# Reordering vector and scalar work in the last gate and around the second block's norm

## The diff under test

In the last gate, ScalarE's list and VectorE's list are put in another order. VectorE's `gate_root(6)` moves ahead of `gate_add(5)`. ScalarE's sigmoid of product 6 moves ahead of `gate_square(4)` and `gate_square(5)`, so that it stands ahead of three of them (4, 5 and 6). Around the second block's norm, the low half of weight block `B_V2 + 1` moves from inside `add_normed`, after its step 1, to a place ahead of it. Nothing is computed otherwise.

```diff
@@ scalar_engine, last gate
                 e.activation(x, x, ACT.Sigmoid).then_inc(s_gg, 1)
                 if m == 0:
                     hi_to(B_GP + 8)
-                for n in {3: (0,), 4: (1, 2), 5: (3, 4, 5), 6: (6,)}.get(m, ()):
+                for n in {3: (0,), 4: (1, 2), 5: (3,), 6: (4, 5, 6)}.get(m, ()):
                     gate_square(n)
@@ vector_engine, second block's norm
-            lo_to(B_V2 + 1)
-            add_normed(1, FD, COL_G3, rb[:, 1, 0:S], 4, NM, L, N_IN2, COL_GMIX, a2h, a2l, {1: B_V2 + 2, 3: B_V2 + 3, 6: B_V2 + 4})
+            lo_to(B_V2 + 2)
+            add_normed(1, FD, COL_G3, rb[:, 1, 0:S], 4, NM, L, N_IN2, COL_GMIX, a2h, a2l, {3: B_V2 + 3, 6: B_V2 + 4})
@@ vector_engine, last gate
             for m in range(8):
                 gate_root(m)
                 if m in (0, 2):
                     lo_to(B_GP + (7 if m == 0 else 8))
-                for n in {2: (0,), 3: (1,), 4: (2, 3), 5: (4, 5), 6: (6,), 7: (7,)}.get(m, ()):
+                for n in {2: (0,), 3: (1,), 4: (2, 3), 5: (4,), 6: (5, 6), 7: (7,)}.get(m, ()):
                     gate_add(n)
```

## The computation

```python
# end of the first block
ffn = (jax.nn.gelu(u_gate, approximate=True) * u_val) @ w_down[layer]
h = h + rms_norm(ffn, norm_gains[layer, 3])
...
# start of the second block
h = rms_norm_2(x, g_mix[i])
proj = h @ w_in[i]
...
# end of the second block
x = x + jnp.square(jax.nn.relu(h2 @ w_ff1[i])) @ w_ff2[i]
gate_p = jax.nn.sigmoid(rms_norm_2(x, g_ple[i]) @ w_ple_gate[i])
x = x + gate_p * (p[i] @ w_ple[i])
...
return rms_norm_2(x, g_final)
```

## Baseline

| | |
|---|---|
| median of 3 | 913.38 us (912.55 to 914.41) |
| the profiled execution, its own time | 912.92 us |
| its span | 911.7 us |
| busy, TensorE / VectorE / ScalarE / GpSimd | 99% / 75% / 52% / 7% |
| granted TensorE clock, mean | 0.997 |
| chain that ended last | PE 95%, DVE 2%, ACT 1%, DMA 1% |

### One profiled run, no edit

One profiled execution on the slowest core, in us unless ns is written; L12 is line 12 of the kernel. 1 busy time (PEld: TensorE's weight loads), 2 busy tenths in 40 slices (PEclk: granted clock), 3 DMA queues, 4 the chain that ended last, 5 costly groups with the idle time before them and its releaser, 6 DMA issues.

```text
span 911.7 us, 17845 instructions
## 1 busy us (share of the span) xinstructions
PE 902.5 (99%) x7210; PEld 870.9 (96%) x7210; DVE 682.3 (75%) x1206; ACT 478.1 (52%) x844; POOL 59.7 (7%) x123
## 2 busy tenths in 40 slices
PE   9999999999999999999999999999999999999997
PEld 7899989999999999997999989999999999999997
DVE  8775666778888878889799877786767666666686
ACT  5366354555655545566465744554335544444466
POOL 6023000120000000000000000000102000000001
PEclk9999999999999999999999999999999999999998
DMA  8543443545556656555654363656556666666651
GB/s 320 180 157 116 140 135 117 176 142 181 162 177 195 185 173 198 184 183 161 195 152 124 115 205 118 186 184 175 185 150 188 206 185 185 185 186 185 187 160 48
DMA packets 42689, 154.72 MB, mean 170 GB/s; under 512 B 4720, under 2 KB 5232, under 8 KB 42480
## 3 DMA queue, kind: packets, MB, share of 16 engines
q1 hardware_dynamic: 42608, 153.59, 54.2%
HBM read 152.52 MB, written 1.05 MB: 168 GB/s over the span
## 4 chain that ended last, share of the span: by engine, by line
PE 95%; DVE 2%; ACT 1%; DMA 1%; issue 0%; SPq 0%
PE bank L272 94%; DMA raw<-in_wts 1%; DVE wl L1326 1%; DVE xc L1939 0%; DVE tmpb L1937 0%; DVE tmpb L1594 0%; DVE xc L1603 0%; DVE a2l L1334 0%; PE bank L452 0%; DVE va L1955 0%; ACT tmpb L1296 0%; PE bank L663 0%; DVE tmpb L1932 0%; ACT rb L874 0%; ACT wh L868 0%
## 5 line engine op out<-in xcount | busy, mean ns | idle before, releaser
L1326 DVE TENSOR_TENSOR wl<-raw,wh 128x1024 fp32r<-128x1024 f32 x284 | 351.4, 1246 | 94.6 <-ACT wh L868 92.6
L868 ACT ACTIVATE wh<-raw 128x1024 fp32r<-128x1024 f32 x248 | 259.2, 1053 | 159.1 <-PE bank L272 149.0
L272 PE MATMUL bank<-a2h,wh 128*128 128x256 f32 x896 | 253.8, 284 | 0.0
L272 PE MATMUL bank<-a2h,wl 128*128 128x256 f32 x896 | 250.5, 280 | 0.0
L272 PE MATMUL bank<-a2l,wh 128*128 128x256 f32 x896 | 248.5, 280 | 0.0
L272 PE MATMUL bank<-a1h,wh 128*128 128x258 f32 (+1 forms) x800 | 226.1, 284 | 0.7 <-issue 0.6
L272 PE MATMUL bank<-a1h,wl 128*128 128x258 f32 (+1 forms) x800 | 223.7, 281 | 0.0
L272 PE MATMUL bank<-a1l,wh 128*128 128x258 f32 (+1 forms) x800 | 220.2, 282 | 0.0
L272 PEld LDWEIGHTS bank<-a2h,wh 128*128 128x128 f32 x896 | 168.9, 188 | 3.0 <-issue 2.7
L272 PEld LDWEIGHTS bank<-a2h,wl 128*128 128x128 f32 x896 | 168.7, 188 | 0.0
L272 PEld LDWEIGHTS bank<-a2l,wh 128*128 128x128 f32 x896 | 167.7, 188 | 0.3
(11 more groups left out here) (245 smaller groups left out, 1008.3 us busy)
## 6 DMA issues: line engine op xcount, KB each, us to landing
raw<-in_wts SPq DMA_DIRECT2D x284, 512.0 KB, 3.8
csb<-in_cst SPq DMA_DIRECT2D x1, 1428.0 KB, 9.9
out<-va SPq DMA_DIRECT2D x2, 512.0 KB, 3.0
xc<-in_xT SPq DMA_DIRECT2D x1, 544.0 KB, 5.6
raw<-in_wts SPq DMA_DIRECT2D x2, 256.0 KB, 3.7
xc<-in_xT SPq DMA_DIRECT2D x1, 276.0 KB, 3.0
xc<-in_xT SPq DMA_DIRECT2D x1, 272.0 KB, 4.9
va<-in_pT SPq DMA_DIRECT2D x1, 256.0 KB, 3.9
```

The source lines that it names most:

```text
L272: return e.matmul(o, lhsT, rhs, start=start, stop=stop, skip_group_check=True)
L868: e.activation(wh[:, i % NHL, :], raw[:, i % NRAW, :], ACT.Copy).then_inc(s_hi, 1)
L1326: e.tensor_tensor(lo, src, hi.bitcast(F32), ALU.subtract).then_inc(s_lo, 1)
```

## On the chip

Change in run time: -0.18%.

The changed kernel takes 911.71 us (median of 17, 910.62 to 912.74) against 913.08 us (median of 17) for the kernel before: ratio 0.9982, 95% interval 0.9976 to 0.9988, that is 1.1 to 2.2 us less. The profiled execution took 911.43 us, with a span of 910.2 us.

A forecast was written before the change was run, and what follows sets the result against it. TensorE, with 95% of the chain of waits, was taken to set the time, so only its idle time counts: 1.0 us (norm) + 0.6 us (gate) = 1.6 us off 913.4, giving 911.8 us, range 911.0 to 913.2.

The forecast's parts named there:

- The norm's low half: Second block's norm: low half into VectorE's 0.95 us hole closes TensorE stalls of 0.34 and 0.48 us, about 1.0 us.
- It arrives at the end: From the first value products to the last gate TensorE shows no wait on another engine, so about 1.0 us arrives.
- The gate's ring: Last gate: sum, squares and sigmoid hold up VectorE's last product; reordered, about 1.2 us less up to its last square.
- The cap on it: Last gate: TensorE's transposes and token sums, idle 0.57 us before the last sums, cap the gain at about 0.6 us.
- The way to the other side: Norm and gate: longer overhang, later weights and a later last sigmoid behind three pairs of ACT work, giving 914.0 us.
- The rival that all of VectorE's 1.16 us arrives: Last gate, both orders alone: all of 1.2 us arrives, ratio 0.9987, norm worth next to nothing; no chance given.

## Afterwards

### Why the prediction was right

The forecast was 911.8 us in a range of 911.0 to 913.2; 911.71 us was measured, ratio 0.9982 (0.9976 to 0.9988). The main cause of the gain is that TensorE, which carries 95% of the chain, lost two sets of idle time: 1.04 us in the first value products behind the norm and 0.73 us in front of and in the last token sums. Their sum of 1.77 us lies within the 1.1 to 2.2 us of the interval. That the absolute time was met to 0.1 us is partly luck: the forecast took 1.6 us off a kernel before of 913.4 us, which measured 913.08 in the end, and the medians differ by 1.37 us.

- **The norm's low half: about 1.0 us.** The step was that a low half of weights (1.22 us on VectorE) fits into a hole of 0.95 us, that its overhang costs 0.1 us, and that two stalls of TensorE of 0.34 and 0.48 us, in which it waited for a low half of the new activation, close with small ones beside them, put at 0.25 us. The traces have an overhang of 0.10 us, both stalls closed, and the first set of value products at 11.29 instead of 12.43 us, that is 0.82 us of stalls and 0.32 us beside them. With this part alone the kernel had a ratio of 0.9988 (0.9979 to 0.9996), and the stage was 1.05 us shorter.
- **It arrives at the end.** The step rested on TensorE showing no wait on another engine from there to the last gate. From the second set of value products to the gate's transposes the kernel takes 475.76 us before and 475.79 after.
- **The gate's ring: 1.2 us less on VectorE.** The step was that, for products 5 to 7 of the gate, sum 5 (VectorE), square 5 and sigmoid 6 (ScalarE), sum 6 (VectorE), square 6 and sigmoid 7 (ScalarE) stand in one ring, a chain that goes back and forth between the two engines' lists and holds up VectorE's last square. The last square came 1.16 us sooner. Both orders are needed: with VectorE's alone the ratio was 1.0002 (0.9993 to 1.0011), with ScalarE's alone 1.0007 (0.9998 to 1.0017), as in each case the other engine still holds the ring shut.
- **The cap on it.** The step was that TensorE's row of transposes and token sums lets through only what it was idle, about 0.6 us. With four transposes left out (0.44 us of TensorE), the changed kernel lost 0.44 us from its end stage (3.59 to 3.15 us), and the kernel before lost none (4.32 us both times). The size was off: 0.73 us came through. The idle bracket of 0.57 us counts from the modelled end of the group before. By starts, the last of that group's four sums begins at 904.88 us and they follow each other every 0.11 us, so TensorE could have gone on at 904.99 and stood idle 0.70 us until 905.69. The other 0.03 us is in the last four sums: from their start to the logarithm it is 0.65 us behind the gap and 0.62 us when they run on without one (904.83 less 904.21).
- **What was not named.** Product 6 cost VectorE nothing where it now stands. It was moved under an add of GpSimd, and before the change VectorE's multiply of tile 5, which ran beside that add, took 0.97 us; the product reads PSUM and took 0.42 us there, the multiply behind it 0.63. By an estimate from these rows sum 5 would otherwise have come 0.34 us later; with VectorE's order alone up to 0.35 us of loss were expected, and none was measured. In the changed kernel the end would have absorbed such a delay, as the last square is ready 0.52 us before it is needed (next point), so this bears on the 1.16 us on VectorE and not on the 0.73 us that arrive.
- **The way to the other side** (a longer overhang and later release of weights, and the last sigmoid late behind three squares, 914.0 us) did not come: the first value product started 0.10 us later and no more, sigmoid 7 started at 901.90 us, 0.04 us behind the end of VectorE's product 7 and right behind the last copy, and the last square was ready at 903.69, 0.52 us before TensorE came to it at 904.21.

The rival that all of VectorE's 1.16 us arrives, and the norm gives next to nothing, falls with the two halves run apart: the norm's gives 1.05 us of its stage, the gate's 0.73.

With the gate's part alone the ratio was 0.9995 (0.9987 to 1.0004). That interval holds the 0.7 us of its trace as well as zero; the measured times by themselves do not prove this part, and the reading rests on the stage lengths in the traces and on the pair of runs with the transposes left out.

### What to carry to other kernels

Where one engine is 99% busy, look up its few idle brackets, and price a change by the idle time it closes, counted by starts where the ends are modelled (here 0.70 us, not 0.57), and not by how much sooner the feeding engine is done: here 1.16 us on VectorE were worth 0.73. In this kernel the ring through two in-order lists opened only when both were reordered; either one alone gave nothing. When effects are near 0.1% of the time, measure each stage from a mark inside its own trace, as the work ahead of it shifted by up to 1.7 us between traces.

### What the runs showed of the hardware

VectorE's instructions with both inputs in SBUF were stretched when they started while a GpSimd add of two SBUF operands ran: 0.97, 0.85 and 0.62 us before the change for multiplies and adds that otherwise take 0.42 to 0.43. In each case they ended about 0.3 us behind GpSimd's add (for instance 900.57 us, with the add's end at 900.28). One that had started first kept its time: VectorE's add at 899.26 us took 0.43, with GpSimd's add starting at 899.51. The instruction that takes one input from PSUM stayed at 0.41 and 0.42 us beside the same adds. This agrees with the Trainium skill, page "SBUF — State Buffer", section "Who interferes with whom": a VectorE instruction with two SBUF inputs contends with a GpSimd instruction that reads SBUF, and one with at most one SBUF input, outside the 2-port modes, doesn't. In this kernel VectorE's PSUM reader was worth putting under GpSimd's add: sum 5 came no later for it.

TensorE's granted clock fell from 1.00 to 0.50, that is from 2.4 to 1.2 GHz, near the end of each of these kernels, behind the last products, when TensorE had only transposes, token sums and then nothing to do. In the kernel before it fell after the logarithm had started (1.00 from 906.0 to 906.4 us, 0.91 from 906.4 to 907.0, 0.50 from 907.0). In the run with ScalarE's order alone it fell inside the last four token sums (1.00 from 906.4 to 906.7 us, 0.53 from 906.7 to 907.3), and from their start to the logarithm it took 0.81 us instead of 0.65. A stage length of 0.1 us is read only with the clock beside it.
